# Second block, from the mixing to the first trip of the feed-forward: four up-projection slabs taken chunk by chunk, and two sums of squares moved to the pool

**Trace summary.** How to read it: one execution, slowest core, us unless ns; L and a number is a source line. 1 busy time by engine, 2 the same in 40 slices (tenths; PEclk the granted TensorE clock), 3 DMA queues, 4 the chain that set the end, 5 groups by cost and what they waited for, 6 DMA issues and landing times.

```text
span 1922.2 us, 27068 instructions
## 1 busy us (share of the span) xinstructions
PE 1834.1 (95%) x8975; PEld 1459.0 (76%) x8975; DVE 1341.0 (70%) x1909; ACT 970.0 (50%) x1548; POOL 191.7 (10%) x135
## 2 busy tenths in 40 slices
PE   6899999999999889999999999997998999999998
PEld 5675688888888776678888888887565678888887
DVE  6889777777655789967777755595676477777543
ACT  5458764444433448855444433574655554444322
POOL 0200120000133100020000033200012300000010
PEclk9999999999999999999999999999999999999999
DMA  5230133333233311033333233434000223332332
GB/s 171 58 84 1 55 88 99 98 97 92 80 97 100 104 39 56 1 100 98 98 98 94 78 96 97 115 84 143 1 1 1 88 66 98 96 91 86 91 97 74
DMA packets 285095, 154.46 MB, mean 80 GB/s; under 512 B 16949, under 2 KB 283095, under 8 KB 285015
## 3 DMA queue, kind: packets, MB, share of 16 engines
q1 hardware_dynamic: 284596, 153.26, 27.5%
q10 hardware_dynamic: 419, 0.17, 0.0%
HBM read 151.31 MB, written 2.10 MB: 80 GB/s over the span
## 4 chain that ended last, share of the span: by engine, by line
PE 77%; DVE 12%; issue 6%; ACT 4%; DMA 0%; DVEq 0%; POOL 0%; SPq 0%; ACTq 0%; POOLq 0%
PE bank L536 23%; PE bank L537 23%; PE bank L538 23%; DVE cacc L1633 3%; PE bank L897 1%; DVE w_lo L1496 1%; PE bank L937 1%; PE bank L916 1%; DVE nmax L1699 1%; ACT w_hi L1092 1%; DVE pr L1940 1%; PE bank L683 1%; DVE nmax L1924 1%; DMA x_in<-in_x 0%; DVE tz L1507 0%
## 5 line engine op out<-in xcount | busy, mean ns | idle before, releaser
L1092 ACT ACTIVATE w_hi<-raw 128x1024 fp32r<-128x1024 f32 (+3 forms) x345 | 337.0, 985 | 549.5 <-PE bank L538 545.2
L1496 DVE TENSOR_TENSOR w_lo<-raw,w_hi 128x1024 fp32r<-128x1024 f32 (+3 forms) x345 | 406.9, 1186 | 280.7 <-ACT w_hi L1092 279.1
L536 PE MATMUL bank<-h_hi,w_hi 128*128 128x512 f32 x1448 | 571.8, 395 | 5.7 <-DVE w_lo L1496 5.3
L537 PE MATMUL bank<-h_lo,w_hi 128*128 128x512 f32 x1448 | 567.6, 392 | 0.0
L538 PE MATMUL bank<-h_hi,w_lo 128*128 128x512 f32 x1448 | 567.0, 392 | 0.0
L536 PEld LDWEIGHTS bank<-h_hi,w_hi 128*128 128x128 f32 x1448 | 274.6, 190 | 67.8 <-issue 6.4
L537 PEld LDWEIGHTS bank<-h_lo,w_hi 128*128 128x128 f32 x1448 | 274.3, 189 | 58.5 <-issue 1.9
L538 PEld LDWEIGHTS bank<-h_hi,w_lo 128*128 128x128 f32 x1448 | 274.4, 189 | 57.9
L536 PE MATMUL bank<-a_hi,w_hi 128*128 128x512 f32 x528 | 206.1, 390 | 0.0
L538 PE MATMUL bank<-a_hi,w_lo 128*128 128x512 f32 x528 | 205.5, 389 | 0.0
L537 PE MATMUL bank<-a_lo,w_hi 128*128 128x512 f32 x528 | 205.4, 389 | 0.0
(11 more groups left out here) (313 smaller groups left out, 2218.2 us busy)
## 6 DMA issues: line engine op xcount, KB each, us to landing
raw<-in_w_up SPq DMA_DIRECT2D x132, 512.0 KB, 3.7
raw<-in_w_in SPq DMA_DIRECT2D x39, 512.0 KB, 3.9
raw<-in_w_down SPq DMA_DIRECT2D x48, 384.0 KB, 3.1
raw<-in_w_down SPq DMA_DIRECT2D x48, 320.0 KB, 2.9
raw<-in_w_o SPq DMA_DIRECT2D x16, 512.0 KB, 3.5
raw<-in_cmp_w SPq DMA_DIRECT2D x8, 512.0 KB, 3.9
raw<-in_w_out SPq DMA_DIRECT2D x8, 512.0 KB, 4.4
raw<-in_w_uq SPq DMA_DIRECT2D x8, 288.0 KB, 3.0
```

The costliest lines, as they stand in the source:

```text
L536: mm(o, wh, mh, start=start, stop=False)
L537: mm(o, wh, ml, start=False, stop=False)
L1092: last = A_(dst(w_hi), src(raw), ACT.Copy)
L1496: last = v.tensor_tensor(dst(w_lo), src(raw), dst(w_hi).bitcast(f32), ALU.subtract)
```

**Starting point.**

| what | value |
|---|---|
| median of 3 runs | 1923.36 us (1922.63 to 1924.6) |
| the profiled execution: its time, its span | 1924.04 us, 1922.2 us |
| mean granted clock of PE | 0.982 of full speed |
| PE busy | 1834.1 us, 95% of the span |
| DVE, ACT, POOL busy | 1341.0 us (70%), 970.0 us (50%), 191.7 us (10%) |
| chain that ended last | PE 77%, DVE 12%, issue 6%, ACT 4% |
| one split: ACT part, DVE part (means over 345) | 985 ns, 1186 ns |
| stretch of the change in the span | about 1510 to 1580 us |

**Computes.**

```python
mixed = jnp.concatenate([o_nsa, o_swa], axis=-1) @ w_out
h = h + rms_norm(mixed, attn_post_norm)

hn = rms_norm(h, ffn_pre_norm)
u = causal_dwconv(hn @ w_up, conv_w, conv_b)
gate, up = jnp.split(u, 2, axis=-1)
y = (jax.nn.gelu(gate, approximate=True) * up) @ w_down
return h + rms_norm(y, ffn_post_norm)
```

**Change tried.**

- **Squares from the banks.** ACT squares all eight banks of the mixing into `xsq` (now 8 chunks) and writes `mixp` straight from the bank. The copy `mix` is gone, and so are POOL's own squarings.
- **Both sums added by POOL.** POOL adds the eight (for the mixing: the first seven) squares into `ssq`. ACT and DVE split that sum into two parts (`s_mix`), and PE sums them with two matmuls by ones in the fast float32 form. For the mixing one float32 matmul of the last chunk follows.
- **Four slabs chunk by chunk.** U0, U1 and U3 are split into a buffer of their own (`w_first`), U2 into the usual slot, all during the mixing. PE then runs chunks 0 to 5 through all four slabs, and the last two chunks slab by slab in the order U2, U0, U1, (second sum), U3, into banks 4, 5, 6, 3.
- **The second trip's first slabs.** U4 and U5 are split ahead of the first trip of `up`. In that first trip no split stands any more (`ahead=True`, `first=True`); the split of U6 is the first one of the second trip.
- **DVE's loop.** `tz`, `x` of one chunk stand together, and `h_lo` one chunk behind instead of two.

Core of the diff:

```diff
             for k in range(KD):
-                pe.wait_ge(xsq_done.sem, k + 1)
-                last = mm(STAT[:, :], ones[:, :], xsq[:, k % 4, :], start=k == 0, stop=k == KD - 1)
...
-                up_chunk(0, k)
-                if k >= 4:
-                    up_chunk(1, k - 4)
...
+            for k in range(KD - 2):
+                for s in range(4):
+                    up_chunk(s, k)
+            for s in FIRST_ENDS:
+                for k in range(KD - 2, KD):
+                    up_chunk(s, k)
+                if s == 1:
+                    pe.wait_ge(rstd_done.sem, rstd_done.at(N, 5))
+                    sum_parts(N, SUM_PRE, s_mix, 1)
+            for s in range(4):
+                if s == 3:
+                    pe.wait_ge(zr_done.sem, zr_done.at(N, 4))
+                up_slab(G2 + 1, N, 1, s, S2_UP, range(KD), None, free=True)
...
-                        split(L, g, s0 + s + SPL)
+                        if not ahead:
+                            split(L, g, s0 + s + SPL)
...
-                A_(mix[:, m, :], bank[m][:, :], ACT.Copy).then_inc(mix_done.sem, 1)
...
+                A_(xsq[:, i, :], bank[m][:, :], ACT.Square).then_inc(mixsq_done.sem, 1)
+                A_(mixp[:, m, :], bank[m][:, :], ACT.Copy, scale=cols[:, C2_APOST + m:C2_APOST + m + 1]).then_inc(mixp_done.sem, 1)
+                if 3 <= i < 5:
+                    split_first(i - 3)
+                if i == 5:
+                    split(N, G2, S2_UP + 2, after=S2_O + 7)
+                    split_first(3)
+                if i == KD - 2:
+                    act.wait_ge(ssq_done.sem, ssq_done.at(N, Q2_MIX))
+                    sum_high(s_mix, 0, ssq[:, :])
             inv_root(N, 5, 0, D)
-            squares_ring(KD, C2_FPRE)
+            for c in range(KD):
+                gain_high(N, KD + c + 1, c, cols[:, C2_FPRE + c:C2_FPRE + c + 1])
+                A_(xsq[:, c, :], x[:, c, :], ACT.Square).then_inc(xsq_done.sem, 1)
+            split(N, G2, S2_UP + 4, after=S2_UP + 1)
+            split(N, G2, S2_UP + 5, after=S2_UP)
+            act.wait_ge(ssq_done.sem, ssq_done.at(N, Q2_PRE))
+            sum_high(s_mix, 1, ssq[:, :])
             inv_root(N, 6, 0, D)
...
-                        split(g, s0 + s + SPL)
+                        if not first:
+                            split(g, s0 + s + SPL)
...
-                    v.tensor_tensor(tz[:, i % 2, :], mixp[:, i, :], rstd[:, 0, :], ALU.mult).then_inc(op2.sem, 1)
...
+                    dve.wait_ge(op2.sem, i + 1)
+                    v.tensor_tensor(x[:, i, :], x[:, i, :], tz[:, i % 2, :], ALU.add).then_inc(x_done.sem, 1)
...
+            split(G2, S2_UP + 4)
+            sum_low(N, SUM_PRE, s_mix, 1, ssq[:, :])
+            split(G2, S2_UP + 5)
...
+            up(G2, N, 0, S2_UP, tap2, 6, first=True)
...
-            squares(N, n_mix + 1, KD - 2, lambda c: mix[:, O_ORDER[c], :], lambda c: pool.wait_ge(mix_done.sem, c + 1), 4, False)
+            sums_of(mixsq_done, 2 * (PAIRS + 1), KD - 1, 4)
+            sums_of(xsq_done, Q2_MIX, KD, 5)
```

More of the change, by code:

```diff
@@ L579, in _, with up_slab @@
                 turn_rows(b)
-            def up_slab(g, L, i, s, s0, order, k0, between=None):
+            def up_slab(g, L, i, s, s0, order, k0, between=None, free=False):
                 slab_ready(g, s0 + s)
-                pe.wait_ge(z_done.sem, z_done.at(L, i * 4 + (s - 3)))
+                if not free:
+                    pe.wait_ge(z_done.sem, z_done.at(L, i * 4 + (s - 3)))
                 w = parts(s0 + s, KD, P)
@@ L987, in _ @@
                 last.then_inc(o2_even.sem if i % 2 == 0 else slab_used.sem, 1)
-            n_mix = 2 * (PAIRS + 1) + KD - 1
-            pe.wait_ge(ssq_done.sem, ssq_done.at(N, n_mix - 1))
             pe.wait_ge(rstd_done.sem, rstd_done.at(N, 4))
[L991 to L1002, removed]
-            def up_chunk(s, k):
-                last = mm3(bank[s][:, :], (w[s][0][:, k, :], w[s][1][:, k, :]), (h_hi[:, k, :], h_lo[:, k, :]),
+            sum_parts(N, SUM_MIX, s_mix, 0, stop=False)
+            pe.wait_ge(mixsq_done.sem, KD)
+            mm(STAT[:, :], ones[:, :], xsq[:, KD - 1, :], start=False, stop=True).then_inc(stat_done.sem, 1)
+            def up_chunk(s, k):
+                w = parts(S2_UP + s, KD, P) if s not in FIRST_W else [
+                    w_first[:, FIRST_W.index(s), x, :].rearrange("p (k n) -> p k n", k=KD) for x in range(2)]
+                if k == 0:
+                    slab_ready(G2, S2_UP + s)
+                if s in (0, 2):
+                    pe.wait_ge(op_lo.sem, op_lo.at(N, KD + k + 1))
+                last = mm3(bank[FIRST_B[s]][:, :], (w[0][:, k, :], w[1][:, k, :]), (h_hi[:, k, :], h_lo[:, k, :]),
                            k == 0, k == KD - 1)
@@ L1007, in up_chunk @@
                     last.then_inc(slab_used.sem, 1)
[L1009 to L1021 removed]
+            for k in range(KD - 2):
[11 more added lines that the diff above has]
+                up_slab(G2 + 1, N, 1, s, S2_UP, range(KD), None, free=True)
+            with pe.Fori(2, KF // 2) as i:
                 up(i + G2, N, i, S2_UP, range(KD))
@@ L1080, in _, with split @@
                 act.dma_start(dst, src).then_inc(rows_ready[0], 16)
-            def split(L, g, n0):
+            def split(L, g, n0, after=None):
                 act.wait_ge(raw_ready[n0 % RAW], (g + (n0 // RAW + 1)) * 16)
@@ L1145, in _, with up @@
             act.wait_ge(cols_done.sem, 3)
-            def up(g, L, i, s0, c_w1, c_b, fn, table=None):
+            def up(g, L, i, s0, c_w1, c_b, fn, ahead=False):
                 for j in range(2):
                     for s in (2 * j, 2 * j + 1):
-                        split(L, g, s0 + s + SPL)
-                        if s == 0 and table is not None:
-                            nc.scalar.preload_act_table(table)
+                        if not ahead:
+                            split(L, g, s0 + s + SPL)
                         act.wait_ge(zr_done.sem, zr_done.at(L, i * 4 + (s + 1)))
@@ L1331, in _, with split_first @@
             N = DEPTH
[L1333 to L1339, removed]
+            def split_first(s):
+                n0 = S2_UP + s
+                act.wait_ge(raw_ready[n0 % RAW], (G2 + (n0 // RAW + 1)) * 16)
+                A_(w_first[:, FIRST_W.index(s), 0, :], raw[:, n0 % RAW, :], ACT.Copy).then_inc(hi_ready.sem, 1)
             def step2(n0):
@@ L1958, in _, with split_first @@
                     split(G2, S2_O + 1 + SPL)
-            for n in range(2, KD):
+            for n in range(2, 6):
                 split(G2, S2_O + n + SPL)
+            def split_first(s):
+                n0, b = S2_UP + s, FIRST_W.index(s)
+                dve.wait_ge(hi_ready.sem, G2 * RAW + n0 + 1)
+                v.tensor_tensor(w_first[:, b, 1, :], raw[:, n0 % RAW, :], w_first[:, b, 0, :].bitcast(f32), ALU.subtract)\
+                    .then_inc(lo_ready.sem, 1)
+            split_first(0)
+            split_first(1)
+            split(G2, S2_UP + 2)
+            split_first(3)
+            sum_low(N, SUM_MIX, s_mix, 0, ssq[:, :])
             dve.wait_ge(rstd_done.sem, rstd_done.at(N, 5))
             dve.wait_ge(mixp_done.sem, KD)
-            for i in range(KD + 2):
+            for i in range(KD + 1):
                 if i < KD:
@@ L2094, in _, with sums_of @@
                     lambda c: pool.wait_ge(y_done.sem, y_done.at(N, c + 1 if c < 2 else 4 + c + 1)), 3, True)
-            n_mix = 2 * (PAIRS + 1)
-            squares(N, n_mix + 1, KD - 2, lambda c: mix[:, O_ORDER[c], :], lambda c: pool.wait_ge(mix_done.sem, c + 1), 4, False)
-            squares_down(N, lambda i, m: zr[:, m, :], 5, n_mix + KD, 2 * KD, False)
+            def sums_of(done, n0, count, stat):
+                pool.wait_ge(stat_done.sem, stat_done.at(N, stat))
+                pool.wait_ge(done.sem, 2)
+                first(xsq[:, 0, :], xsq[:, 1, :], ALU.add)
+                for c in range(2, count):
+                    pool.wait_ge(done.sem, c + 1)
+                    add(xsq[:, c, :], ssq_done.at(N, n0 + c - 1))
+            sums_of(mixsq_done, 2 * (PAIRS + 1), KD - 1, 4)
+            sums_of(xsq_done, Q2_MIX, KD, 5)
+            squares_down(N, lambda i, m: zr[:, m, :], 6, Q2_DN, 2 * KD, False)
 _INS = ["x", "positions", "g_mix", "w_in", "g_q", "w_uq", "g_kv", "w_ukv", "w_dw_conv", "b_dw_conv", "g_conv_ln",
```

53 lines of the change are left out of this document (27 added, 26 removed).

**Predicted.** PE was taken as the bound, busy 95%, with DVE and ACT keeping ahead. U6 starting 5.1 us later plus 2.5 us of clock made 7.6 us, added to 1923.36: 1931.0 us, slower by 0.4%; range 1926.0 to 1934.5.

**Effect.** New time over old: 1.0033, so close to no change.

The changed kernel takes 1930.31 us (median of 8 runs, 1927.41 to 1933.55) against 1924.11 us for the kernel before, timed beside it (8 runs, 1922.63 to 1924.69). The ratio is 1.0033, with an interval of 1.0022 to 1.0044: it is slower by about 6 us. Its profiled span is 1928.3 us, against 1922.2.

A forecast was written before the change was run, and what follows sets the result against it.

The forecast's parts named there:

- What PE saves: Sums of the mixing and the chunk loop: fewer, faster matmuls, about 8.5 us less PE work, the most the change gains.
- The first rival: First trip: DVE's and ACT's chain does not hold PE, the 4.4 us stay, 1919.0 us, faster; chance 5%.
- The second root: Second norm's sum waits behind two splits on ACT; `zr` of U0 starts at 1563.7, 9.3 us later than before.
- U6: Slab after the first trip: its split stands behind that trip, PE idles 9.4 us, the slab starts 5.1 us later.
- The clock behind the stop: PE after its idle time ahead of U6: lower granted clock costs 2.5 us, bounds nothing and 3.4.
- DVE's loop: Chunk loop of the mixing's norm: 17.2 us, plus 6.2 us from POOL's adds; last `h_lo` ends at 1557.3.
- The mixing's norm: Sum and root after the mixing: DVE's loop starts at 1533.9 instead of 1534.15, 0.25 us earlier.

The follow-up runs named there:

- four ahead: Changed kernel with every trip of `up` but the last splitting four slabs ahead, the last two ahead; 1927.88 us, ratio 1.0024 to the kernel before.
- the run with one column: Changed kernel with POOL adding one column of the second sum's squares instead of 512; 1930.44 us, ratio 1.0036 to the kernel before.

**Why the prediction was right, point by point.**

The prediction of 1931.0 us is 0.7 us from the measured median, and its decisive steps are seen in the traces (times on the clock of before, 0.94 us added):

- *What PE saves.* U4 was to start at 1563.4; it started at 1563.44. With the stop taken away the changed program takes 1918.6 to 1919.9 us. The first rival, in which the chain does not hold PE, had been worked out as 1919.0 (by its own figures, 1567.71 and 1563.4, the gain is 4.3 us and not 4.4). So the gain that the change can have was sized rightly; the changed kernel does not get it.
- *The second root.* Predicted 1563.7, measured 1563.71. The order on ACT (splits, then the sum) is as told; with the sum first, U6 came 1.4 us earlier. The prediction called this step the decisive one. No run settles that: putting the sum first brought `zr` of U0 only 0.9 us forward, of the 9.3 us by which it is later than before, and PE still stopped for 7.2 us.
- *U6.* Predicted a stop of 9.4 us and a start 5.1 us late; measured 8.05 and 3.9. The term that was mis-sized is the chain from `zr` of U0 to `zr` of U4: 18.1 predicted, 16.95 measured. I had taken its steps from the first trip of before, which ran inside the loop. In the changed kernel this trip stands outside it, and the steps follow more closely. The largest part, some 0.15 us at each of the four slabs, lies between `zr` and DVE's first tap, with ACT's tap between them: 1.56 us (1574.52 to 1576.08) where 1.71 was counted. DVE's two taps take 1.53 us with no gap (1576.08), in the loop 0.75 and 0.75 with 0.16 between (1581.66, 1582.57), and `a_lo` waits 0.70 us for ACT, not 0.93. That it is the loop is borne out where U6 and U7 were split early: there the second trip stands outside too, and its taps have the short form:

```profile
1580.85 1.53 DVE L1602 SCALAR_TENSOR_TENSOR tz<-zr,cols,tz 128x510 f32<-128x510 f32 x2 [0.89 <-ACT tz L1160]
```

- *The clock behind the stop.* Predicted 2.5 (bounds 0 and 3.4); U6 shows 3.05 in the changed kernel's trace, and 1.8 behind the same stop in the run with one column. So 2.5 lies between two executions, and the 0.55 us by which it seems too small is no more than their difference.
- *DVE's loop.* Predicted 6.2 us for POOL; measured 6.4 between the loops with and without the adds. Its end, 1557.0, and U2's end, 1558.1, are within 0.3 us of the forecast. That is luck in part: the loop began 0.45 us later than forecast (1534.34 against 1533.9), and without the adds it lasts 16.2 us and not 17.2, because `x` follows the `tz` that it needs after 0.72 us (1532.57 to 1533.29 with one column) and not after 0.84. The part of it on the path was given as 1.0 us; the run without the adds has 0.7.
- *The mixing's norm.* Predicted 0.25 us earlier, measured 0.2 us later (loop start 1534.34). The failed term is POOL's add beside DVE's splits: 1.35 + 0.3 us were counted, and the last one took 2.30:

```profile
1526.58 2.30 POOL L2035 TENSOR_TENSOR ssq<-ssq,xsq 128x512 f32<-128x512 f32 x1 [1.05 <-ACT xsq L1454]
```

That the sum came out so near is luck in part. The start of U6, 1.2 us too late, and the clock loss, 0.55 us too small in this trace, have opposite signs: 7.6 us forecast, 3.9 + 3.05 = 7.0 in the traces. And the 7.6 us were added to 1923.36, the median of three runs; the eight runs beside the changed kernel have 1924.11, so the measured difference is 6.2 us, 1.4 us less than forecast.

One statement of the prediction did not hold in the experiments, though it did for the changed kernel: that DVE needs about 4 us of 5.44 a slab, so that later splits come in time. It is true only where nothing ties DVE to PE; four ahead, it did not catch up over nine trips.

**What to carry to other kernels.**

When one engine is let ahead of those that consume its results, look where the work that feeds it stands in the consumers' programs: a feed placed behind old results is as late as they are. Count the lag in slabs and ask at which place it falls due; feeding further ahead only moves that place, while leaving out single feeds, one slab of lag at a time, paid it here at no more than 0.4 us. A busy share of 95% before and after told nothing of it; the row of the one long wait did.

**What was not expected of the hardware.**

When DVE's loop and POOL's adds run beside each other, both get longer. DVE's steps and POOL's adds of the changed kernel, from 1537.5 to 1541.5 us:

```profile
1538.05 1.77 DVE L1999 SCALAR_TENSOR_TENSOR h_lo<-x,cols,h_hi 128x512 fp32r<-128x512 f32 x1
1539.75 1.77 DVE L1993 TENSOR_TENSOR tz<-mixp,rstd 128x512 f32<-128x512 f32 x1
```

```profile
1537.56 1.72 POOL L2030 TENSOR_TENSOR ssq<-xsq 128x512 f32<-128x512 f32 x1 [8.68 <-ACT xsq L1467]
1539.49 1.48 POOL L2035 TENSOR_TENSOR ssq<-ssq,xsq 128x512 f32<-128x512 f32 x1 [0.21 <-ACT xsq L1467]
```

Each add costs just one DVE step 1.03 to 1.10 us (0.74 to 1.77, 0.68 to 1.77), six steps 6.4 us in all, and the add itself takes 1.5 to 1.8 us instead of the 1.33 that the last one took when DVE had all but ended. The Trainium skill's rule in "SBUF — State Buffer", section "Who interferes with whom", that the two lock each other out for a whole instruction, fits the form of these rows: a step is either stretched or not touched. The amount by which I had applied it, the add's full 1.29 to 1.35 us, is too high for this pair.

The eight runs of the changed kernel spread over 6.1 us, those of before beside it over 2.1. That is not the change's doing: in the later batches the kernel before spreads over 6.0 us too (27 runs, 1921.53 to 1927.56). No run here tells why.
